# Old window rows copied later, the samples' values in four column groups, and the forgetting bias added in one pass

**Trace summary.** The page is one execution under the profiler, slowest core; times in us unless marked ns, Lnnn a source line. Parts: engine busy times, 40 slices in busy tenths (PEclk is TensorE's granted clock), DMA queues, the critical chain, the costliest instruction groups (busy, mean ns, idle before and its releaser), DMA issues.

```text
span 373.0 us, 5907 instructions; the slowest of 8 cores (351.0 to 373.0 us)
## 1 busy us (share of the span) xinstructions
PE 340.5 (91%) x2626; PEld 204.2 (55%) x2626; DVE 87.1 (23%) x152; ACT 112.2 (30%) x175; POOL 23.0 (6%) x44
## 2 busy tenths in 40 slices
PE   0889955999999999889996899999999999999997
PEld 0589944788427999768832355353343343443332
DVE  1992232310050034641002053303110020202001
ACT  3865465341041045935010254151121200101000
POOL 2233000010000000001016000000000000000000
PEclk9988875888888888868999699999999999999999
DMA  7999988930052900750009999999999999999101
GB/s 207 328 329 355 299 140 146 286 142 0 0 225 98 320 36 2 272 179 0 2 21 196 286 324 347 350 335 333 354 338 319 335 340 272 336 353 347 73 0 44
DMA packets 14347, 80.86 MB, mean 217 GB/s; under 512 B 2788, under 2 KB 3236, under 8 KB 7088
## 3 DMA queue, kind: packets, MB, share of 16 engines
q1 hardware_dynamic: 11136, 74.97, 62.7%
q0 software_dynamic: 1184, 4.23, 4.1%
q10 hardware_dynamic: 2000, 1.26, 1.9%
HBM read 79.51 MB, written 5.13 MB: 227 GB/s over the span
## 4 chain that ended last, share of the span: by engine, by line
PE 86%; DVE 5%; issue 4%; DMA 3%; ACT 2%; SPq 0%; ACTq 0%
PE psum L892 24%; PE psum L974 17%; PE psum L898 14%; PE psum L915 12%; PE psum L885 4%; DMA unit_place<-win 3%; PE psum L837 3%; PE psum L856 2%; PE psum L986 2%; DVE w_rest L637 2%; PE psum L858 1%; PE psum L1051 1%; PE psum L1116 1%; PE psum L1032 1%; ACT w_rounded L460 1%
## 5 line engine op out<-in xcount | busy, mean ns | idle before, releaser
L892 PE MATMUL psum<-unit_place,normed 128*64 128x512 f32 (+1 forms) x192 | 40.4, 563 | 0.0
L637 DVE TENSOR_TENSOR w_rest<-unit_place,w_rounded 128x2048 fp32r<-128x2048 f32 x8 | 18.3, 2289 | 36.7 <-ACT w_rounded L460 36.6
L974 PE MATMUL psum<-w_rounded,x_rounded 128*128 128x512 f32 (+1 forms) x80 | 23.6, 445 | 3.0 <-DVE w_rest L637 3.0
L892 PEld LDWEIGHTS psum<-unit_place,normed 128*64 128x64 f32 x192 | 12.9, 137 | 21.6 <-issue 21.6
L898 PE MATMUL psum<-unit_place,normed 128*32 128x256 f32 x352 | 23.2, 382 | 0.0
L974 PE MATMUL psum<-w_rest,x_rounded 128*128 128x512 f32 (+1 forms) x80 | 22.7, 433 | 0.0
L974 PE MATMUL psum<-w_rounded,x_rest 128*128 128x512 f32 (+1 forms) x80 | 22.1, 425 | 0.0
L892 PE MATMUL psum<-unit_place,hidden 128*64 128x512 f32 x88 | 21.3, 605 | 0.0
L974 PEld LDWEIGHTS psum<-w_rounded,x_rounded 128*128 128x128 f32 (+1 forms) x80 | 15.6, 196 | 8.6 <-issue 4.6
L915 PE MATMUL psum<-x_rounded,w_rounded 128*128 128x258 f32 x128 | 19.6, 313 | 0.0
L898 PEld LDWEIGHTS psum<-unit_place,normed 128*32 128x32 f32 x352 | 11.1, 110 | 15.2 <-issue 8.9
(11 more groups left out here) (248 smaller groups left out, 419.6 us busy)
## 6 DMA issues: line engine op xcount, KB each, us to landing
unit_place<-win SPq DMA_DIRECT2D x20, 1024.0 KB, 16.6
unit_place<-ff SPq DMA_DIRECT2D x16, 1024.0 KB, 16.4
unit_place<-dn SPq DMA_DIRECT2D x11, 1024.0 KB, 22.4
unit_place<-ff SPq DMA_DIRECT2D x8, 768.0 KB, 19.6
unit_place<-wo SPq DMA_DIRECT2D x4, 1024.0 KB, 12.8
unit_place<-wx SPq DMA_DIRECT2D x4, 1024.0 KB, 15.1
x_whole<-x SPq DMA_DIRECT2D x4, 516.0 KB, 10.2
win_k<-sk SPq DMA_DIRECT2D x1, 2040.0 KB, 38.8
```

The costliest lines, as they stand in the source:

```text
L637: V.tensor_tensor(ring_rest[s], ring_raw[s], wh[:, q % 2].bitcast(f32), ALU.subtract).then_inc(wl_ok, 1)
L892: i = mm(out[64 * h:64 * h + 64, 0:n], x_[:, 0:OWN], w_[:, n * h:n * h + n], start=first, stop=last)
L974: i = mm(bank[b][0:m], xpart[e][:, k, t * 128:t * 128 + m], w_part(blk[br], k)[a], start=(n == 0 and k == 0), stop=(n == 2 and k == KT - 1))
```

**Old kernel.**

| | before |
|---|---|
| median of 3 runs | 374.7 us (lowest 373.95) |
| the profiled execution | 374.94 us |
| its span on the slowest core (core 4) | 373.0 us |
| spans of the eight cores | 351.0 to 373.0 us |
| TensorE matmul busy | 340.5 us (91%) |
| ScalarE, VectorE, GpSimd busy | 112.2, 87.1, 23.0 us |
| bytes moved by DMA | 80.86 MB, mean 217 GB/s |
| win_k copy, win_v copy, issue to landing | 38.8 us, 49.3 us |

**Task.**

```python
z = rmsnorm(x, norm1_g) @ w_in      # q, k, v of two attentions, f, two gates
logf = jax.nn.log_sigmoid(ff + b_f)
# forgetting attention, prompt and sample
c = jnp.cumsum(logf, axis=1)
s = q @ k.T * SCALE + c_query - c_key        # then causal softmax, @ v
# dilated window attention of the sample: keys and values are the old
# rows and the new ones; the last 1024 rows are returned
new_window = jnp.concatenate([old_rows, new_rows], axis=1)[:, -1024:]
# merge, then x + SwiGLU(rmsnorm(x)), hidden width 2816
```

**Change tried.** Three parts are changed. The window copies are issued later in the same queue: the one of keys behind four more weight units, the one of values behind the last units before the attention. The samples' tile of the values (24 matmuls per branch) is replaced by a job `vg`, eight float32 matmuls that leave partial sums in four groups of 32 partitions, a copy, and a job `vt`, one matmul that adds the groups. The forgetting bias is held in 40 rows: rounded values in rows 0 to 7 and what rounding left in rows 32 to 39, against a rounded selector that has both, so that one float32r matmul adds it; for that, job `c` makes its sums twice, in the first rows of one PSUM bank and from row 32 of another, VectorE forms the rest, and GpSimd rounds the selector.

```diff
+        group_sum = c2[:, M_SUM:M_SUM + 32]
+        CS = room(NP * 128)
+        cs, csr = [at_("consts_head_rows", CS, [NP * 128], t, part=40) for t in (f32, f32r)]
...
+        VS = room(2 * W)
+        vs, vs_parts = at_("sample_new_values", VS, [2, W], part=DS), at_("sample_new_value_parts", VS, [2, W])
...
-        V_TILES = [("v", 0, t) for t in range(5)], [("v", 1, t) for t in range(5)]
-        JOBS = ([("k", i) for i in range(4)] + [("q", 0), ("r",), ("f",)] + V_TILES[0] + [("ft",), ("g", 0), ("c",)] +
-                [("k", i) for i in range(4, 8)] + [("q", 1)] + V_TILES[1])
+        V_TILES = [("v", 0, t) for t in range(4)], [("v", 1, t) for t in range(4)]
+        JOBS = ([("k", i) for i in range(4)] + [("vg", 0), ("q", 0), ("r",), ("f",), ("vt", 0)] + V_TILES[0] + [("ft",), ("g", 0), ("c",)] +
+                [("k", i) for i in range(4, 8)] + [("vg", 1), ("q", 1), ("vt", 1)] + V_TILES[1])
...
+            for n in range(RING, RING + 4):
+                unit(n)
             sp.dma_start(win_k, sk[DS:PAST]).then_inc(win_stored, 16)
+            for n in range(RING + 4, U_WO + 2):
+                unit(n)
             sp.dma_start(win_v, sv[DS:PAST]).then_inc(win_stored, 16)
-            for n in range(RING, U_WO + 2):
-                unit(n)
...
+            nc.gpsimd.memset(negc.bitcast(f32), 0.0).then_inc(init_ok, 1)
...
+            pool.wait_ge(init_ok, 5)
+            pool.wait_ge(c2_in, 48)
+            nc.gpsimd.tensor_copy(csr, cs).then_inc(sel_ok, 1)
...
-                    nc.scalar.copy(rxT[:, 0:4], bank[b][:, 0:512:128])
-                    nc.scalar.copy(rxT[0:DS, 4:5], bank[b + 1][0:DS, 0:1]).then_inc(main_used, 1)
+                    nc.scalar.copy(rxT, bank[b][:, 0:512:128]).then_inc(main_used, 1)
                     act.wait_ge(main_used, j + 1)
                 elif job[0] == "v":
                     br, t = job[1:]
-                    if t < 4:
-                        nc.scalar.activation(vr[:, br, t], bank[b], ACT.Copy, scale=rxT[:, t:t + 1]).then_inc(main_used, 1)
-                    else:
-                        nc.scalar.activation(vs[:, br], bank[b][0:DS, :], ACT.Copy, scale=rxT[0:DS, 4:5]).then_inc(main_used, 1)
+                    nc.scalar.activation(vr[:, br, t], bank[b], ACT.Copy, scale=rxT[:, t:t + 1]).then_inc(main_used, 1)
+                elif job[0] == "vg":
+                    nc.scalar.copy(vs_parts[:, job[1]], bank[b]).then_inc(main_used, 1)
+                elif job[0] == "vt":
+                    nc.scalar.copy(vs[:, job[1]], bank[b][0:DS, :]).then_inc(main_used, 1)
...
-                    nc.scalar.copy(negc, bank[b][0:H, :]).then_inc(main_used, 1)
+                    act.wait_ge(init_ok, 5)
+                    nc.scalar.copy(negc[0:H], bank[b][0:H, :])
+                    nc.scalar.copy(negc[32:32 + H], bank[7][32:32 + H, :]).then_inc(main_used, 1)
...
+                if q in (2, 6):
+                    dve.wait_ge(main_ps, job_no[("vg", q // 4)] + 1)
...
+            dve.wait_ge(main_used, job_no[("c",)] + 1)
+            V.tensor_tensor(negc[32:32 + H], bank[7][32:32 + H, :], negc[32:32 + H].bitcast(f32), ALU.subtract).then_inc(ncl_ok, 1)
...
-                    i = mm(score_bank(n), cs[:, 128 * n:128 * n + 128], negc, start=False, stop=True)
+                    i = mm(score_bank(n), csr[:, 128 * n:128 * n + 128], negc, start=False, stop=True)
...
-                    if j == 4:
-                        pe.wait_ge(xo_ok, 1)
                     for m in range(4):
                         for k in range(KT):
                             i = narrow(bank[b][:, m * OW:m * OW + OW], w_whole(n0 + k // 4, k % 4)[:, m * 128:m * 128 + 128], xo[:, k],
                     br, t = job[1:]
                     if t == 0:
                         kv_ready(2 * br + 1)
-                    m = min(128, NT - 128 * t)
                     for n, (a, e) in enumerate(PASSES):
                         for k in range(KT):
-                            i = mm(bank[b][0:m], xpart[e][:, k, t * 128:t * 128 + m], w_part(blk[br], k)[a],
+                            i = mm(bank[b], xpart[e][:, k, t * 128:t * 128 + 128], w_part(blk[br], k)[a],
                                    start=(n == 0 and k == 0), stop=(n == 2 and k == KT - 1))
                     i.then_inc(main_ps, 1)
+                elif kind == "vg":
+
+                    n0 = U_OF[(VF, VDW)[job[1]]]
+                    wait_unit(pe, n0)
+                    wait_unit(pe, n0 + 1)
+                    if job[1] == 0:
+                        pe.wait_ge(xo_ok, 1)
+                    for k in range(KT):
+                        g = 32 * (k % 4)
+                        i = mm(bank[b][g:g + 32], xo[:, k, S0:OW], w_whole(n0 + k // 4, k % 4), start=(k < 4), stop=(k >= 4), skip_group_check=True)
+                    i.then_inc(main_ps, 1)
+                elif kind == "vt":
+                    pe.wait_ge(main_used, job_no[("vg", job[1])] + 1)
+                    if job[1] == 0:
+                        pe.wait_ge(c2_in, 48)
+                    mm(bank[b][0:DS], group_sum[:, 32 - DS:32], vs_parts[:, job[1]], start=True, stop=True).then_inc(main_ps, 1)
...
-                        out = bank[b][0:H, 128 * c:128 * c + 128]
-                        i = mm(out, lf[:, c], ntri, start=True, stop=(c == 0))
-                        if c:
-                            i = mm(out, lf[:, 0] if c == 1 else lq[:, c - 2], ones_neg, start=False, stop=True)
+                        for g in (0, 32):
+                            out = bank[7 if g else b][g:g + H, 128 * c:128 * c + 128]
+                            i = mm(out, lf[:, c], ntri, start=True, stop=(c == 0), skip_group_check=True)
+                            if c:
+                                i = mm(out, lf[:, 0] if c == 1 else lq[:, c - 2], ones_neg, start=False, stop=True, skip_group_check=True)
...
+            pe.wait_ge(sel_ok, 1)
+            pe.wait_ge(ncl_ok, 1)
...
+    c2[:, M_SUM:M_SUM + 32] = p[:, None] % 32 == np.arange(32)[None, :]
...
+            cs[g:g + H, 128 * n:128 * n + 128] = (h == 2 * n + p[None, :] // HD)
```

More of the change, by code:

```diff
@@ L68 @@
 M_NEW = M_ROW + ND + DS
-C2_END = M_NEW + DS
+M_SUM = M_NEW + DS
+C2_END = M_SUM + 32
 S_PAGE = 128
@@ L122, in program @@
         dswrow, newmask = c2[:, M_ROW:M_ROW + ND + DS], c2[:, M_NEW:M_NEW + DS]
-        cs = put("consts_head_rows", [NP * 128], part=H)
+        group_sum = c2[:, M_SUM:M_SUM + 32]
+        CS = room(NP * 128)
+        cs, csr = [at_("consts_head_rows", CS, [NP * 128], t, part=40) for t in (f32, f32r)]
         cp = put("consts_page_rows", [S_PAGE + NPG], part=NPG * H)
@@ L141, in program @@
         xpart = (xh, xl)
-        rx, rxT = put("x_rstd", [NT]), put("x_rstd_by_token", [5])
+        rx, rxT = put("x_rstd", [NT]), put("x_rstd_by_token", [4])
         cache = at_("fox_pages", XA, [NPG, 2 * W + H])
@@ L157, in program @@
         kN = put("sample_new_keys", [2 * NP, DS])
-        vs = put("sample_new_values", [2, W], part=DS)
+        VS = room(2 * W)
+        vs, vs_parts = at_("sample_new_values", VS, [2, W], part=DS), at_("sample_new_value_parts", VS, [2, W])
         WA = room(2 * UNIT)
@@ L207, in program @@
         lfc, lfpre = put("logf_pages", [NPG, H]), put("logf_page_prefix", [NPG + 1, H])
-        negc = put("minus_cumsum", [TP], part=H)
+        negc = put("minus_cumsum", [TP], f32r, part=40)
         negs = at_("minus_cumsum_sample", QA, [NPG, PAGE], part=NPG * H)
@@ L236, in program @@
         init_ok, idx_ok, gain_ok = sem("eps_and_zeros_laid"), sem("page_rows_ready"), sem("gains_ready")
+        sel_ok, ncl_ok = sem("head_rows_rounded"), sem("cumsum_rest_ready")
         xsq_ok, xsqv_ok, xsum_ok, xms_ps, xln_ok, xrs_ok = sem("x_squared_even"), sem("x_squared_odd_and_summed"), sem("x_squares_summed"), sem("x_mean_in_psum"), sem("x_mean_log"), sem("x_rstd_ready")
@@ L303, in wait_unit @@
             eng.wait_ge(w_in[place_of(n)], 16 * use_of[n] + 16)
-        LAST_JOB = {KF: ("k", 3), QF: ("q", 0), VF: ("v", 0, 4), GA: ("g", 0), KDW: ("k", 7), QDW: ("q", 1), VDW: ("v", 1, 4)}
+        LAST_JOB = {KF: ("k", 3), QF: ("q", 0), VF: ("v", 0, 3), GA: ("g", 0), KDW: ("k", 7), QDW: ("q", 1), VDW: ("v", 1, 3)}
         def wait_block_used(eng, blk):
@@ L421, in _ @@
             nc.gpsimd.tensor_scalar(sink, sinr, gain[:, G_KDS:G_KDS + 1], None, ALU.mult).then_inc(gain_ok, 1)
-            pool.wait_ge(init_ok, 4)
+            pool.wait_ge(init_ok, 5)
+            pool.wait_ge(c2_in, 48)
+            nc.gpsimd.tensor_copy(csr, cs).then_inc(sel_ok, 1)
             for br in range(2):
@@ L528, in _ @@
                     round_w(2 if job[1] == 3 else 6)
-                if job == ("v", 0, 4):
+                if job == ("v", 0, 3):
                     round_w(4)
@@ L970, in _ @@
                         kv_ready(2 * br + 1)
-                    m = min(128, NT - 128 * t)
                     for n, (a, e) in enumerate(PASSES):
                         for k in range(KT):
```

(14 more changed lines are left out.)

**Outcome.** The edit saved 4.0% of the run time.

The changed kernel took 358.5 us (median of ten runs, lowest 357.64). The ratio to the kernel before is 0.9595, 95% interval 0.9567 to 0.9623; on the 374.7 us of before that is 359.5 us, 15.2 us less. Of ten executions of each kernel several were disturbed (before: 372.8 to 399.18 us, median of all ten 392.45; changed: 357.64 to 381.36 us), so only undisturbed ones are compared, and by the ratio.

The account below looks back on a forecast made before the run. TensorE was taken to bound the kernel where the change acts. Values and bias together give 9 us, the copies 7: 374.7 - 9 - 7 = 358.7 us; predicted 358.5 us, range 351.5 to 366.5.

Parts of the forecast that it names:

- The copies: Window copies issued later: TensorE's 8.42 us standstill at 51.39 us, taken as late instructions, gives back 7 of 8.4 us.
- The column groups: Samples' values in both branches: 24-matmul tiles leave, saving 12.2 us; eight matmuls per branch and a sum add about 5.4.
- the first branch's sum: One summing matmul for the samples' values in the first branch, charged at about 1.0 us.
- In the second branch the sum: The second branch's summing matmul should hide in its wait for the rounded weights.
- The bias: Score bias matmul falls from 1.05 to 0.26 us; four give 3 us, the cumulative sum made twice costs about 1.
- every matmul saved on TensorE shortens the whole: Where the change acts, shortening TensorE should shorten the whole, unless the weight stream behind it becomes the limit.
- The doubled cumulative sum: Cumulative sum for the forgetting bias, made twice: costs about 1 us back.
- The way to no gain: Stall moves with copies; they and cache rows delay feedforward weights, eating 9 us: about 374 us (within 2%: chance 0.10).

**Why the prediction was right, and where it was wrong.**

The forecast was 358.5 us, 16.2 us less than 374.7; the ratio gives 359.5 us, 15.2 less. Main cause: two parts of nearly equal size. Moving the window copies alone gave a ratio of 0.981 (0.974 to 0.987), 6.9 us on a chip where the kernel before took 359.3, by removing a standstill in which TensorE waited for instructions. Replacing the fifth value tile gave about as much again: copies and column groups without the new bias gave 0.962, and groups and new bias without the copies moved 0.981. The third part, the one-pass bias, was forecast at 2 us and gave nothing that can be measured; here the prediction failed.

**The copies, forecast at 7 us: right, size and cause.** TensorE stood still for 8.42 us at 51.39 us, waiting for nothing that the profile shows, while the two 2 MB copies from DRAM to DRAM held the DMA engines (share 1.16, yet 191 GB/s). With only the copies moved, the standstill was gone on all eight cores. With only the copies put back into the changed kernel it was there on all eight, 4.4 to 12.9 us, and at the same place of the stream: after the 343rd matmul on core 4, as before the change, though that was now 16 instructions earlier in the queries, since the new job stood ahead of them. So TensorE lacked instructions, and the packet records show them arriving: on all sixteen cores of these two kernels a 16 KB packet of the instruction queue ended 0.9 to 1.4 us before TensorE went on (core 4 of before: packet from 56.33 to 58.50 us, next product at 59.81). With only the copies moved the same packet started at 44.1 to 47.3 us and not at 52.6 to 61.0, and ended at least 1.9 us before it was needed. What delayed its start is not recorded packet by packet, but the copies ran as packets of 65280 bytes that held a DMA engine for about 6.3 us each, where a weight packet of 8192 bytes took 0.31 us; that the instruction packet stood behind one or two of them fits the spread of the stops. Copies in smaller packets at the old place were not tried. The Trainium skill, Runtime: NRT & Kernel Launch, section on instruction fetch mechanics, says that a sequencer fetches its instructions in blocks through a DMA queue of its own, and that crossing into a new block is mostly hidden. The traces agree with the first half, by the 16 KB packets on an instruction queue and the stop at a fixed count; the second doesn't hold here while the copies run, where a crossing cost up to 12.9 us.

The clock had a small part. In the changed kernel with the copies put back, first query to first value tile took 23.7 us on average, against 16.2 with them moved (and the bias as before), 7.5 us more, where the standstills averaged 7.1 us against 1.3. The other 1.7 us go with the clock: with the copies put back the granted clock fell to 0.50, the lower of the two levels, on all eight cores during the standstill (core 7: 0.50 from 55 to 65 us, 1.00 with them moved). In the kernel before it was 0.50 on core 4 at 60 to 65 us, after the change 0.81 on core 2.

**The column groups, forecast at 12.2 less 5.4, 6.8 us: right in the sum, with one term mis-sized.** On the slowest cores of before and after the value tiles took 6.0 us less in the first branch and 4.7 us less in the second (forecast 6.3 and 5.9). The second figure is small because the kernel before ran its last tiles at full clock (5.57 and 5.70 us each) and the changed one still at 0.81 (6.30 and 6.47 us). The groups cost 2.24 us each (forecast 2.2). On one chip, between the kernel with only the copies moved and the one with copies moved and groups, the time from the first key product to the end of the values fell from 154.3 to 147.4 us, 6.9 us, although in the second 1.3 us of the standstill were left on average. That 6.9 meets 6.8 is partly luck, as costs and gains that the forecast lacked nearly cancel. The term that was mis-sized is the first branch's sum (the matmul that adds the four groups), charged at its own 1.0 us. It costs more: the sum takes the PSUM bank that lets the first value tile start early, so the tile waits for ScalarE's pass over the forget gates, 1.4 to 2.0 us more. Moved behind the value tiles, the sum let the first tile start at once, and TensorE then waited 3.5 us for ScalarE to copy it: 0.9635 for the whole, no gain. In return the groups fill 1.4 us (0.74 and 0.62) in which TensorE had waited for ScalarE around the queries, which the forecast hadn't counted. In the second branch the sum hides as forecast: the wait for the rounded weights fell from 4.4 to 2.1 us.

The Trainium skill, TensorEngine Tiling (Array Packing), section on when to use tiling, gives four column tiles for a stationary width of 32. The trace agrees: at full clock the eight products took 1.92 us, where a single float32 one over 512 columns takes 1.02, so four ran at a time.

**The bias, forecast at 3 less 1, 2 us: wrong.** The step that failed is the one that every matmul saved on TensorE shortens the whole. The bias matmul did become shorter, 0.55 us at a clock of 0.81 and 0.50 at full clock for 1.05, though not the 0.26 us of the forecast, and on four cores the last prompt score came 2.5 us sooner after the values (forecast 3). But the next thing TensorE needs is the sample's cache pages, whose gather starts only when the last value tile is done (its place in memory holds the tokens until then), and whose landing does not depend on the scores. From the end of the values to the first page scores it took, as a mean of the eight cores, 39.0 us with the float32 bias and 39.4 us with the one-pass bias, copies moved in both and no column groups; on those four cores the wait for the pages grew by 2.5 us on average, on one of them from 4.6 to 7.1 us. With the transfers behind the gather held back until all pages had landed, this stretch fell to 31.7 to 34.6 us on those four cores, which shows that the pages set it there. On the other four it stayed at 37 to 38 us; those stood still for 2.7 to 3.2 us in the gate product between the prompt scores instead, and their clock fell. On these four the new bias didn't bring even the last prompt score forward (28.8 us after the values with the old bias, 29.6 with the new). These standstills are not those of the instruction queue: they come at changing counts of instructions, and for those of 0.9 us or more no instruction packet ended in the 12 us before TensorE went on. Their cause stays open, and with it why the bias gained nothing on these four cores. The doubled cumulative sum, charged at 1 us, cost nothing: from the gate's end to the next key products it is 1.8 us before and after; that the two groups of partitions ran side by side fits this, but no run tested it.

**The way to no gain** (the stall moves with the copies, and the feedforward weights start late) did not come. From the page scores to the end it is 139.6 us on average in both kernels. Part of the stall was left in some runs, 1.0 to 3.3 us on six cores of the kernel with copies moved and groups, at the same 343rd matmul.

**What to carry to other kernels.**

When an engine stands still and the profile names no wait, count its instructions up to the gap on several cores, and look in the DMA view for an instruction packet that ends just before it goes on: the same count everywhere and such a packet mean that it waits for its program, and bulk copies that nobody needs soon belong away from that moment. A saving on the busiest engine counts only up to the next event that it doesn't drive; here, on four of the eight cores, a gather released by the value tiles swallowed what was saved behind them. A small job put between large ones also takes a PSUM bank in the rotation, and its cost is then the wait of the job that follows.

**What the hardware showed that was not expected.**

The standstill comes at a fixed count of instructions (the queries split after 127 of their matmuls on all eight cores of the kernel before, and after 111 on all eight with the new job ahead of them), but its length varies from core to core of one execution, 2.3 to 10.6 and 4.4 to 12.9 us, with the same program and the same transfers. A copy of 2 MB from DRAM to DRAM goes as 32 packets of 65280 bytes, and one of them holds a DMA engine for 6.2 us with the copies early and 5.2 us with the copies late (medians of core 4 of before and core 2 of after), against 0.31 us for a packet of 8192 bytes that brings weights. And a gap of this kind can choose the core: in one execution with the copies put back, the core with the 12.9 us one was the slowest, 355.0 us against 343.8 to 350.0 for the seven others.
